# An encoder block on eight cores: V projections moved into the ramp, changed waits between stages, and identity products at the start

### What is the reference?

```python
def reference(x, p, positions, ...):                    # b=8, s=4096, d=1024, one layer
    a = rms_norm(h, g_mix)
    qa, ka, va, qd, kd, vd, gate_na, gate_dil = split(a @ w_in)
    y_na = neighborhood_attention(qa, ka, va, rpb)      # 8 heads, 64-wide grid, 8x16 window
    y_dil = dilated_attention(rotary(qd), rotary(kd), vd)  # groups (128,1),(512,4),(2048,16), 4 heads each
    h = h + (sigmoid(gate_na) * (y_na @ w_branch_na) + sigmoid(gate_dil) * (y_dil @ w_branch_dil)) @ w_out
    h = h + square(relu(rms_norm(h, g_mlp) @ w_up)) @ w_down      # d_ff = 4096
    h = h + sigmoid(rms_norm(h, g_ple) @ w_ple_gate) * (p @ w_ple_proj)
    return rms_norm(h, g_final)
```

### Which lines change?

V of chunks 0 to 5 is projected in chunks 7 to 10 of the ramp instead of 8 to 13, in the PSUM banks that the attention will use. The conversion of load 8 is issued in chunk 14 instead of 5. The first four weight slots are loaded once the last rotary sums are made, not once their copies have landed. For token group 0, VectorE multiplies the gates in place, without waiting for the other engines' end of the second stage; GpSimd adds five columns, VectorE three. TensorE multiplies the identity by itself, 16 times at the start and 8 times after each of the first seven tiles.

```diff
+RAMP_V = {7: (0,), 8: (1, 2), 9: (3, 4), 10: (5,)}
+POOL_ADDS = 5
+def v_chunks(dc):
+    if dc in RAMP_V:
+        return RAMP_V[dc]
+    return (dc - VLAG,) if 6 <= dc - VLAG < N_DIL else ()
+        def dv_ring(c):
+            return (OB, ob) if c < 3 else (SC, sc) if c < 6 else (PJ, pj)
...
-                if dc == N_DIL + 1:
-                    for part in range(2):
-                        for half in range(2):
-                            w.wait_ge("qkd", N_DIL // 8 - 1, part, half)
+                if dc == N_DIL:
+                    for half in range(2):
+                        w.wait_ge("dproj", N_DIL - 1, half)
+                        w.wait_ge("rot", N_DIL - 1, half)
                     for l in range(4):
                         load_slot(l)
...
-                if dc == NLAG + 1:
+                if dc == 14:
                     convert(8)
...
+            def first_gates():
+                for c in range(POOL_ADDS):
+                    w.wait_ge("mm_na", 0, c)
+                    w.wait_ge("mm_dl", 0, c)
+                    e.tensor_tensor(out=mxT[:, c, :], in0=sg0[:, 2 * c, :], in1=sg0[:, 2 * c + 1, :], op=ALU.add).then_inc(
+                        pool_done.up(("mxT", 0, c), ("early_added",)), 1)
...
-            gates(0)
+            first_gates()
...
+            def keep_busy():
+                for k in range(8):
+                    e.matmul(banks[SC][:, 0:128], lhsT=identb[:, :], rhs=identb[:, :], start=True, stop=True, skip_group_check=True)
...
                 m.then_inc(pe_done.up(("T", t), ("free", "an", t)), 1)
+                if t < 7:
+                    keep_busy()
...
-                bk = banks[PJ + pj.take(w, "dV", dc)]
+                first, ring = dv_ring(dc)
+                bk = banks[first + ring.take(w, "dV", dc)]
...
+            keep_busy()
+            keep_busy()
             for t in range(4):
                 transpose_norm(t)
...
-                    if hs and 0 <= dc - VLAG < N_DIL:
-                        dproj_v(dc - VLAG)
+                    for c in v_chunks(dc)[-1:] if hs else v_chunks(dc)[:-1]:
+                        dproj_v(c)
...
-                    if dc == NLAG + 2 and hs:
+                    if dc == NLAG + 1 and hs:
                         ones()
...
             ended(3, "dve", dve_done)
-            for en in ("pe", "act", "pool", "dve"):
-                w.wait_ge("end", 3, en)
...
-                        i = mmr.take(w, part, g, c)
...
-                        gate = sg[sgr.held(part, g, c)][:] if g else sg0[:, 2 * c + ("na", "dl").index(part), :]
-                        e.tensor_tensor(out=mm_[i][:], in0=banks[ps.held("br" + part, g, c)][:, :], in1=gate, op=ALU.mult).then_inc(
+                        if g:
+                            gate, out = sg[sgr.held(part, g, c)][:], mm_[mmr.take(w, part, g, c)][:]
+                        else:
+                            gate = out = sg0[:, 2 * c + ("na", "dl").index(part), :]
+                        e.tensor_tensor(out=out, in0=banks[ps.held("br" + part, g, c)][:, :], in1=gate, op=ALU.mult).then_inc(
...
+                    if g == 0:
+                        w.wait_ge("early_added")
+                        w.wait_ge("early_read")
...
             gates(0)
+            for en in ("pe", "act", "pool", "dve"):
+                w.wait_ge("end", 3, en)
+            for c in range(POOL_ADDS, 8):
+                for part in ("na", "dl"):
+                    w.wait_ge("mm_" + part, 0, c)
+                e.tensor_tensor(out=mxT[:, c, :], in0=sg0[:, 2 * c, :], in1=sg0[:, 2 * c + 1, :], op=ALU.add).then_inc(
+                    dve_done.up(("mxT", 0, c), ("early_read",)), 1)
```

More of the change, by code:

```diff
@@ L1265, in dv_out @@
                 e.copy(out=vd[i][:, :, :].rearrange("p b (g j) -> p b g j", g=3)[:, :, 0:3:2, :],
-                       in_=banks[PJ + pj.held("dV", dc)][:, :].rearrange("p (b h j) -> p b h j", b=4, h=2)).then_inc(
-                    act_done.up(("vd", dc), ("free", "pj", "dV", dc)), 1)
+                       in_=banks[first + ring.held("dV", dc)][:, :].rearrange("p (b h j) -> p b h j", b=4, h=2)).then_inc(
+                    act_done.up(("vd", dc), ("free", ring.name, "dV", dc)), 1)
             def dil_exp(x):
@@ L1320, in act_program @@
                         dil_exp(x)
-                    if hs == 1 and 0 <= dc - VLAG < N_DIL:
-                        dv_out(dc - VLAG)
+                    for c in v_chunks(dc)[-1:] if hs else v_chunks(dc)[:-1]:
+                        dv_out(c)
                     a = dc - DLAG - 1
```

### What did one profiled run look like?

One profiled execution on the slowest core, in us unless ns is written; L12 is line 12 of the kernel. 1 busy time (PEld: TensorE's weight loads), 2 busy tenths in 40 slices (PEclk: granted clock), 3 DMA queues, 4 the chain that ended last, 5 costly groups with the idle time before them and its releaser, 6 DMA issues.

```text
span 2286.1 us, 36691 instructions; the slowest of 8 cores (2251.7 to 2286.1 us)
## 1 busy us (share of the span) xinstructions
PE 2085.9 (91%) x12240; PEld 1034.5 (45%) x12464; DVE 1037.2 (45%) x1505; ACT 823.4 (36%) x1367; POOL 704.6 (31%) x736
## 2 busy tenths in 40 slices
PE   4889897688889768999999999999999999999898
PEld 2444443355555533444444444444444444444343
DVE  5768776446665534315315323423423432431424
ACT  4668785043455452303303313212322321331312
POOL 4543345655785233005104103202302401400301
PEclk9999998799999979999999999999999999999999
DMA  6829896889888657645844844755665575474543
GB/s 199 247 57 229 172 174 137 155 150 169 142 161 172 145 154 226 223 157 161 252 154 147 245 174 166 207 199 152 191 228 166 153 253 151 141 242 160 142 158 98
DMA packets 154277, 400.56 MB, mean 175 GB/s; under 512 B 78960, under 2 KB 101616, under 8 KB 125296
## 3 DMA queue, kind: packets, MB, share of 16 engines
q1 hardware_dynamic: 76944, 328.60, 43.7%
q0 software_dynamic: 9568, 52.83, 15.6%
q10 hardware_dynamic: 67584, 16.79, 4.6%
HBM read 368.81 MB, written 62.39 MB: 189 GB/s over the span
## 4 chain that ended last, share of the span: by engine, by line
PE 73%; DMA 13%; issue 4%; POOL 4%; DVE 3%; ACT 2%; SPq 1%; DVEq 0%; POOLq 0%; ACTq 0%
PE bank L1129 19%; PE bank L1143 19%; PE bank L1167 4%; PE bank L1090 4%; PE bank L1157 4%; PE bank L1095 4%; DMA y_keep<-s_yst 4%; PE bank L965 3%; DMA s_cs<-cs_keep 3%; PE bank L1103 2%; PE bank L888 2%; DMA s_kd<-s_AB 2%; PE bank L899 2%; PE bank L979 2%; POOL s_yst L670 1%
## 5 line engine op out<-in xcount | busy, mean ns | idle before, releaser
L1143 PE MATMUL bank<-s_slot,s_uT 128*128 128x512 bf16 x2008 | 441.2, 379 | 2.1
L1129 PE MATMUL bank<-s_cT,s_slot 128*128 128x512 bf16 x1755 | 385.8, 379 | 1.9
L820 POOL TENSOR_SCALAR s_stat<-s_stat 128x1 f32<-128x1 f32 x96 | 28.5, 297 | 946.7 <-ACT s_junk L1358 943.6
L1143 PEld LDWEIGHTS bank<-s_slot,s_uT 128*128 128x128 bf16 x2048 | 200.4, 98 | 241.6
L1681 DVE TENSOR_TENSOR s_uT<-s_sg 128x512 bf16<-128x512 f32 x256 | 177.3, 693 | 268.2 <-ACT s_sg L1391 268.2
L1358 ACT ACTIVATE s_junk<-s_hh 128x1024 bf16<-128x1024 f32 x96 | 101.3, 1055 | 547.9 <-DVE s_hh L1659 514.6
L1659 DVE TENSOR_TENSOR s_hh<-bank,s_hh 128x512 f32<-128x512 f32 x128 | 88.3, 690 | 413.8 <-PE bank L1143 373.3
L1129 PEld LDWEIGHTS bank<-s_cT,s_slot 128*128 128x128 bf16 x1792 | 175.3, 98 | 211.4
L1391 ACT ACTIVATE s_sg<-bank 128x512 f32<-128x512 f32 x256 | 153.1, 598 | 300.8 <-PE bank L1129 299.1
L714 POOL TENSOR_TENSOR s_AB<-s_t 128x512 bf16<-128x512 f32 x93 | 173.1, 1882 | 130.0 <-DVE s_t L1538 86.5
L965 PE MATMUL bank<-s_aT,s_wdl 128*128 128x512 bf16 x723 | 180.7, 395 | 20.1 <-DVE s_t L1538 9.5
(11 more groups left out here) (114 smaller groups left out, 2688.8 us busy)
## 6 DMA issues: line engine op xcount, KB each, us to landing
s_slot<-wSb SPq DMA_DIRECT2D x192, 1024.0 KB, 6.2
wSb<-wS POOLq DMA_DIRECT2D x24, 1024.0 KB, 15.8
s_cs<-cs_keep SPq DMA_DIRECT2D x192, 128.0 KB, 7.0
s_hh<-x SPq DMA_DIRECT2D x8, 2048.0 KB, 20.8
out<-s_hh SPq DMA_DIRECT2D x32, 512.0 KB, 9.8
s_xb<-x SPq DMA_DIRECT2D x28, 512.0 KB, 5.8
s_bias<-rpbx SPq DMA_DIRECT2D x6, 1472.0 KB, 20.9
aT_keep<-s_aT SPq DMA_DIRECT2D x8, 1024.0 KB, 9.5
```

The costliest lines, as they stand in the source:

```text
L1129: m = e.matmul(bk[:, :], lhsT=wu[:, fc % 4, kc, :], rhs=(cT if g < NG - 1 else mxT)[:, kc, :], start=(kc == 0), stop=(kc == 7))
L1143: m = e.matmul(bks[tt][:, :], lhsT=uT[:, fc, tt * 128:(tt + 1) * 128], rhs=wd[:, k, :], start=(fc == 0), stop=(fc == 31))
```

### How long did it take before?

| | us |
|---|---|
| median of 3 runs | 2273.3 |
| profiled execution, its own time | 2288.14 |
| its span on the slowest core | 2286.1 |
| TensorE busy | 2085.9 (91%) |
| VectorE busy | 1037.2 (45%) |
| ScalarE busy | 823.4 (36%) |
| GpSimd busy | 704.6 (31%) |

### What was predicted before the run?

The prediction had the change act on the first 880 us, with TensorE running without gaps later. Ramp, early gates, last stage and identity sum to 8 + 6 + 2 + 1 = 17 us: 2273 - 17 = 2256 us, 2239 to 2270 in 8 of 10 cases.

### What happened to the run time?

New time over old: 0.9961, so close to no change.

The changed kernel takes 2268.55 us (median of 20 runs) beside 2273.49 us of the kernel before (20 runs): ratio 0.9961, 95% interval 0.9948 to 0.9975, about 9 us less (6 to 12). The ratio is not the quotient of the two medians, because it leaves out the slow runs, in which the cores of one die show a lower granted clock and take longer (3 of the 20 of the changed kernel).

What follows compares the result with a forecast made beforehand.

Steps and rivals of the forecast that it cites:

- Ramp, 8 us net: Ramp of the dilated part: q and k copies 6 to 10 us sooner, V fills idle time; 8 us net of 18.
- the strongest way to no gain: Dilated part: the moved 3 MB conversion delays the tables about 20 us, eating the ramp's gain and the rest: near 2277 us.
- Early weights, 6 us: Early gates: four weight tiles requested about 6.5 us sooner, against a wait of 7.78 us for them; gain 6 us.
- Start of the last stage, 2 us kept of 5: Last stage: output projection could start 5 us sooner, but the next group's tokens come late; 2 us kept.
- Products of the identity, 1 us: First 45 us: multiplications of the identity shorten two slow groups at most, a bias load comes behind; gain 1 us.

### Why was the prediction right in direction and too large?

**What happened.** The change gains about 9 us (ratio 0.9961, interval 0.9948 to 0.9975); in the traces 7 us, made of some 3 us from the ramp of the dilated part and up to 4 us from earlier weights for the early gates (the gate columns of the first token group that are computed ahead), while the start of the last stage gives 0. The main reason that it is not more: the ramp (chunks 5 to 13) runs 11.4 us sooner than before, and 8 us of that are lost again because the rotary tables, 128 KB pieces, arrive late, while the three conversions of weights run that GpSimd issues in chunks 10, 11 and 13. With those three conversions left out (three MLP weight tiles then read copies of other weights) a table landed 3.2 us after its issue instead of 20.4 us (medians from 440 to 480 us, slowest core of each), the lead over the kernel before was kept, 18.4 us at chunk 18 instead of 2.4 us, and the kernel took 0.9923 of before.

**The forecast.** 2256 us, a gain of 17 us, from four terms: 8 + 6 + 2 + 1. The measured 2268.55 us lay inside the range of 2239 to 2270 us, 1.5 us below its upper end; each of the first three terms was too large, and the fourth can't be told.

- *Ramp, 8 us net.* The mechanism was right: the copies of q and k came sooner (8.71 us of the chain instead of 17.17), V filled TensorE's idle time, and the later waits for tables grew, on the slowest cores from 15.8 us in all to 19.8 us between 440 and 500 us. The size of what is taken back was off: 3.1 us were left at the last chunk (1.7 to 4.1 over four traces), not 8. The prediction expected longer waits there, but put no price on them from how busy the DMA engines are behind the ramp. The stage view from 440 to 480 us (TensorE, its weight loads, VectorE, ScalarE, GpSimd busy us; granted clock; DMA share; GB/s) shows how busy; it is the same 40 us of each trace, so a kernel that is ahead has later chunks in it. Before:

```profile
440.00:480.00 40.00, 28.37 (x240) 18.18 (x244) 14.25 (x24) 12.38 (x24) 25.66 (x16) 0.83 0.83 133
```

after:

```profile
440.00:480.00 40.00, 18.79 (x107) 8.02 (x105) 17.49 (x20) 9.61 (x18) 20.45 (x13) 0.77 0.96 130
```

and without the three conversions:

```profile
440.00:480.00 40.00, 38.14 (x323) 22.61 (x328) 27.76 (x38) 23.70 (x42) 28.96 (x20) 1.00 0.66 161
```

  In the changed kernel the DMA engines are 96% busy there at 130 GB/s and TensorE has 18.79 us of work in 40; without the conversions it is 66% and 38.14 us. The kernel that reached this stretch sooner waited longer in it. The Trainium skill, page "DMA: Bandwidth & Descriptors", section "Issuing engines are not separate DMA queues", has DMAs of SyncE, ScalarE and GpSimd run on the same 16 engines and interleave there; the trace agrees in so far as VectorE waited 19.8 us for SyncE's tables while GpSimd's conversions ran and not at all without them.

- *The moved conversion.* The prediction had it as the strongest way to no gain: 20 us of delay at chunk 14. With the move kept and the three other conversions left out, no table was waited for between 440 and 500 us. Put back in its old place, it left the last chunk's lead at 4.1 us, against 3.1 with the move. So the move bought 7.4 us in the ramp and paid them back by the last chunk; whether it cost something in the end can't be told at this scatter. Moving V is the part that seems to have stayed: with V back in its old chunks the lead at the last chunk was -0.3 us, in one trace.

- *Early weights, 6 us.* Right in kind: the wait of 7.78 us for the weights went. But that was the slowest core's; in the mean of eight cores it had been 5.6 us. Measured some 4 us at the end of the dilated part, by how much of its lead went when the four weight tiles were requested as late as before, and 2.0 us by the first MLP product. Part of the rest went to a new wait. The tiles now share the queues with the last copies of q and k, which held the chain for 3.21 us before:

```profile
757.59 3.21 DMA s_kd<-s_AB
```

  and hold it for 15.41 us now. VectorE may not copy out the first early gate before they land, and stands 4.60 us for them:

```profile
769.07 0.69 DVE L1617 COPY s_early<-bank 128x512 f32<-128x512 f32 x1 [4.60 <-DMA s_kd<-s_AB]
```

  TensorE in turn waits 2.22 us for VectorE (1.9 and 2.6 us in the means of two traces).

- *Start of the last stage, 2 us kept of 5.* The output projection did start 4.6 us sooner after the first gates (26.6 us instead of 31.2, means of eight cores). The next group's gates then started 4.1 and 4.7 us later after it in two traces: nothing was kept. The prediction had seen the tokens as the next limit and still kept 2 us. With the tokens requested ahead of the weights the gates started 20.2 us after the projection instead of 22.8 us, and the 4.55 us that TensorE stood for the tokens were gone. Some 1.5 us more go to the projection itself, which took 18.5 us before and 19.9 and 20.1 us now, at a mean granted clock of 0.93 before and 0.79 and 0.80 now, after a wait for the sums (5.10 us on the slowest core).

- *Products of the identity, 1 us.* The two slow groups of the first 45 us, eight matmuls of the first projection and eight of the first V, did get shorter in the mean: 3.5 and 3.2 us over the eight cores before, 2.9 and 2.7 us over the seven traces with the products, beside 1.89 us later on. On the slowest cores the first takes 3.57 us in both kernels and only the second changes, from

```profile
40.10 3.07 PE L899 MATMUL bank<-s_wv,s_aTb 128*128 128x512 bf16 x8
```

  to

```profile
39.50 1.89 PE L926 MATMUL bank<-s_wv,s_aTb 128*128 128x512 bf16 x8
```

  Whether that is worth anything isn't seen: the first projection starts at 28.2 us before and 28.3 us with the products, the first scores of the neighbourhood attention at 78.7 and 78.3 us (77.6 to 79.4). Leaving the products out alone wasn't tried, and neither was undoing VectorE's new part in the gates alone.

The ratios of time of the undone parts (0.9988 for the conversion, 0.9996 for V, 1.0009 for the requests of the four weight tiles, 0.9988 for the changed kernel itself on that chip) have intervals of 0.2 to 0.4% each way and don't rank the parts; the shares above come from starts of work in traces, whose repeats lie within 2.4 us of each other, so a share of 2 or 3 us is a likely one and not a shown one. Between 7 us in the traces and 9 us in the times nothing contradicts, and nothing more was settled.

### What carries over to other kernels?

Before counting a gain, look at the stretch that the sooner work runs into: here the DMA share was 0.83 there already and a small load was waited for, and most of the lead was lost there, whatever had made it. Take the terms from starts of work on all cores, stage by stage: here an early part gained 11 us and left 3, and a wait of 7.78 us on the slowest core was one of 5.6 us in the mean. And a request made earlier can share the queues with what was alone before, as the weights did with the last copies, which then took 19 us instead of 7; look who waits for those.

### What did the runs show that was not expected?

Three conversions that move 3 MB each (2 MB read, 1 MB written), in chunks 10 to 13, cost the changed kernel some 15 to 16 us of lead that it never makes up (4.5 us at chunk 14, 2.3 at 18 and 1.7 at 47, against 19.6, 18.4 and 17.6 without them), more than the whole change gains.

The identity products did not bring TensorE to its higher clock ahead of the first projection on the slowest core. The granted clock was at its lower level, 0.50, which is 1.2 of 2.4 GHz, from 20 to 30 us, where TensorE was busy for 6.29 of 10 us:

```profile
10.00:20.00 10.00, 3.53 (x34) 3.18 (x35) 6.42 (x11) 5.21 (x8) 4.02 (x7) 0.73 1.04 252
20.00:30.00 10.00, 6.29 (x51) 5.03 (x50) 5.51 (x9) 3.29 (x6) 1.93 (x4) 0.50 0.97 240
30.00:46.00 16.00, 13.90 (x91) 7.79 (x90) 11.35 (x13) 7.71 (x15) 9.86 (x15) 0.84 0.48 157
```

The Trainium skill, page "TensorE: Matmul & The Clock Gate", Part 1, calls the throttled state the default, which activity releases; the trace agrees in that eight transposes take 1.01 us up to 26 us and 0.61 us from 36 us on, when the first projections had run. The recorded clock is no guide to the very start: in the kernel before the records give 1.00 from 0 to 30 us, while eight transposes take the same 1.01 us there, so the durations are to be trusted.
